# Order of weight loads in a hybrid DeltaNet block: the MLP ring's first slots issued after the projection's last slabs

### What does this kernel compute?

```python
# D_MODEL = SEQ = 1024, 4 DeltaNet heads of 128, 4 pool groups of 128, D_FF = 2816
h = rmsnorm(x, norm1_w)
proj = h @ w_in                       # columns: q, k, v, z, b, a, pools
o_a = gated_deltanet(proj[..., :c_q], proj[..., c_q:c_z], b, a, ...)   # uses z as a gate
o_b = multiscale_pool(proj[..., c_a:], pool_w, pool_b, pool_scale)
x = x + concatenate([o_a, o_b], -1) @ w_out
h = rmsnorm(x, norm2_w)
up = causal_dwconv(h @ w_up, ffn_conv_w) + ffn_conv_b
gate, val = split(up, 2, -1)
x = x + (silu(gate) * val) @ w_down
y = rmsnorm(x, final_norm_w)
```

### What does the change do?

Before, ring slot 0 was issued behind slab 13, slot 1 behind slab 15, slot 2 behind slab 17, and slots 3 and 4 behind slab 19. After, slots 0, 1 and 2 are issued behind slab 19, and slots 3 and 4 behind the last rows of `w_out`. Nothing else differs: sizes, tiles, waits and computation stay.

```diff
             sp.wait_ge(S["m_mm"], 3 * (HEADS - 1))
             sp.dma_start(wo[:, KT - 1:KT, :, :], w_out[:, KT - 1:KT, :, :]).then_inc(S["wo_last_in"], 16)
+
+            for g in range(len(RING_BEHIND), RING):
+                ffn(g)
 
             sp.wait_ge(S["m_mm"], 3 * HEADS)
             sp.dma_start(norm_row, final_norm_w.to_broadcast([P, D])).then_inc(S["norm_row_in"], 16)
...
-RING_BEHIND = (13, 15, 17, 19, 19)
+RING_BEHIND = (19, 19, 19)
```

### Where does the old version spend its time?

The page is one execution under the profiler, slowest core; times in us unless marked ns, Lnnn a source line. Parts: engine busy times, 40 slices in busy tenths (PEclk is TensorE's granted clock), DMA queues, the critical chain, the costliest instruction groups (busy, mean ns, idle before and its releaser), DMA issues.

```text
span 390.7 us, 7442 instructions; the slowest of 8 cores (383.6 to 390.7 us)
## 1 busy us (share of the span) xinstructions
PE 351.2 (90%) x2898; PEld 301.3 (77%) x2898; DVE 237.6 (61%) x534; ACT 178.3 (46%) x396; POOL 131.7 (34%) x133
## 2 busy tenths in 40 slices
PE   0699979999989999799969888997999999999993
PEld 0476858778667786678959766897999999999992
DVE  5999886868967679575855446442543344444433
ACT  2894367374534536225343232302644444444444
POOL 8403354192403542500120051000454444444441
PEclk9999998999999999999977999999999999999998
DMA  6941100105800031000692778500299999998201
GB/s 190 329 176 56 55 0 3 55 0 165 263 6 2 3 107 55 1 2 2 173 291 76 216 228 258 189 29 1 82 309 329 333 340 318 317 319 316 87 2 54
DMA packets 13170, 56.02 MB, mean 143 GB/s; under 512 B 1744, under 2 KB 3024, under 8 KB 10064
## 3 DMA queue, kind: packets, MB, share of 16 engines
q1 hardware_dynamic: 12848, 55.40, 43.3%
q10 hardware_dynamic: 288, 0.16, 0.2%
HBM read 55.03 MB, written 0.52 MB: 142 GB/s over the span
## 4 chain that ended last, share of the span: by engine, by line
PE 70%; DVE 16%; DMA 6%; issue 4%; ACT 3%; DVEq 0%; ACTq 0%
PE ps L1771 20%; PE ps L1396 17%; DMA stage<-in_w_in 4%; PE ps L1597 4%; PE ps L1749 2%; PE ps L1753 2%; PE ps L1751 2%; DVE kv L402 2%; PE ps L1555 2%; DMA t<-in_w_ba 2%; PE ps L1567 2%; PE ps L1451 2%; PE ps L1439 1%; PE ps L1471 1%; PE ps L1536 1%
## 5 line engine op out<-in xcount | busy, mean ns | idle before, releaser
L1771 PEld LDWEIGHTS ps<-kv,ring 128*128 128x128 f32 x704 | 82.1, 190 | 1.7
L612 POOL TENSOR_TENSOR slab_lo<-ring,slab_hi 128x1024 fp32r<-128x1024 f32 x22 | 52.0, 2365 | 91.3 <-ACT slab_hi L871 91.3
L1771 PE MATMUL ps<-kv,ring 128*128 128x130 f32 x704 | 82.3, 275 | 0.0
L1317 DVE SCALAR_TENSOR_TENSOR raw<-ps,cols,raw 128x128 f32<-128x128 f32 x88 | 30.9, 351 | 54.5 <-ACT raw L881 52.9
L1396 PE MATMUL ps<-xw_hi,slab_hi 128*128 128x512 f32 (+1 forms) x120 | 47.7, 398 | 0.0
L1396 PE MATMUL ps<-xw_hi,slab_lo 128*128 128x512 f32 (+1 forms) x120 | 47.6, 396 | 0.0
L1396 PE MATMUL ps<-xw_lo,slab_hi 128*128 128x512 f32 (+1 forms) x120 | 47.4, 395 | 0.0
L881 ACT ACTIVATE raw<-ps,cols 128x128 f32<-128x128 f32 x44 | 20.1, 458 | 35.4 <-PE ps L1771 35.4
L519 POOL TENSOR_TENSOR slab_lo<-stage,slab_hi 128x256 fp32r<-128x256 f32 x24 | 22.1, 952 | 35.5 <-ACT slab_hi L628 35.5
L1396 PE MATMUL ps<-xwn,stage 128*128 128x146 f32 x176 | 27.9, 305 | 5.5 <-DMA stage<-in_w_in 5.5
L1396 PEld LDWEIGHTS ps<-xwn,stage 128*128 128x128 f32 x176 | 25.6, 205 | 6.4 <-DVE z_all L1012 4.0
(11 more groups left out here) (302 smaller groups left out, 689.1 us busy)
## 6 DMA issues: line engine op xcount, KB each, us to landing
ring<-in_w_up SPq DMA_DIRECT2D x22, 1024.0 KB, 7.6
ring<-in_w_down SPq DMA_DIRECT2D x22, 512.0 KB, 8.7
stage<-in_w_in SPq DMA_DIRECT2D x20, 512.0 KB, 5.2
big<-in_xT SPq DMA_DIRECT2D x8, 512.0 KB, 12.0
big<-in_w_out SPq DMA_DIRECT2D x1, 2560.0 KB, 14.2
big<-in_w_out SPq DMA_DIRECT2D x1, 1024.0 KB, 7.0
xwn<-in_xT SPq DMA_DIRECT2D x1, 520.0 KB, 7.0
big<-in_w_out SPq DMA_DIRECT2D x1, 512.0 KB, 7.9
```

The costliest lines, as they stand in the source:

```text
L612: pool_.tensor_tensor(down_lo[:, g % 2, :], ring_down(g), down_hi[:, g % 2, :].bitcast(F32), ALU.subtract)\
L1317: dve.scalar_tensor_tensor(y, bank(up_bank(g, e))[:, LEAD - tap:WIN - tap], cols[:, c + LEAD - tap:c + LEAD - tap + 1], y, ALU.mult, ALU.add)\
L1771: last = pe.matmul(bank(up_bank(g, e))[:, 0:WIN], ring_up(g)[:, e, k, :], h2[:, k, :], start=(k == 0), stop=(k == KT - 1))
```

### How fast was the old version?

| what | value |
|---|---|
| time, median of 3 | 393.7 us |
| spans of the 8 cores | 383.6 to 390.7 us |
| PE busy | 351.2 us (90% of the span) |
| DVE, ACT, POOL busy | 237.6, 178.3, 131.7 us |
| slab into `stage`, issue to landing, min / median / max | 3.0 / 5.2 / 15.9 us |
| ring slot, `w_up` and `w_down`, issue to landing, median | 7.6 and 8.7 us |
| late rows of `w_out`, 1,024 KB and 512 KB, issue to landing | 7.0 and 7.9 us |
| PE waits for a slab in `stage`, from 170 us on | 5.5 us in 3 waits, longest 3.8 us |
| first and last MLP group, start of the up products | 274.9 us, about 5 us from group to group |

### What was predicted before the run?

TensorE was taken to bound the stretch where the change acts. From 393.7 us, 3.8 of waiting and 3 of half clock go, 1 for VectorE and 1 for w_out are added: 389.0 us, range 385.0 to 393.5.

### What happened to the run time?

New time over old: 0.9861, so faster.

The changed kernel takes 388.17 us (median of 4 runs, 386.96 to 389.67), the kernel before in the same comparison 393.77 us (393.34 to 394.39). The ratio is 0.9861, with a 95% interval of 0.982 to 0.9901. In the profiled execution, which took 389.67 us, the spans of the cores are 380.6 to 387.9 us, and the slowest is core 2. The medians given for the experiments are over all executions, also the one of each (5 of the 25 of the kernel before) in which one die ran slower at a lower clock, while the ratios leave those out.

A forecast was written before the change was run, and what follows sets the result against it.

The forecast's parts named there:

- The wait: Before slab 14 in the z and pool part: TensorE's 3.79 us of waiting goes, counted as 3.8 us gained.
- What stays: At the later slabs: slab 19 keeps a wait of 0.77 us; slab 18 was not behind a ring slot.
- The half clock: 200 to 210 us, behind the idle time: clock 0.50 returns to full on most cores, about 3 us gained.
- What comes back as waits for VectorE: Fill at full clock covers less of VectorE's latency, so 1 us of the gain returns as waits.
- The late rows of w_out: Loads issued at 246.9 us, now with 3 MB directly behind: 0 to 2 us lost, taken as 1 us.

### Why was the prediction right, and which of its terms missed?

**The main cause.** Before, the 1.5 MB of the first MLP ring slot stood in the DMA queue directly ahead of slab 14 (the third z slab of the projection; slabs 0 to 11 hold q, k and v), so that this slab took 6.1 to 9.5 us to land where it takes 3.2 to 3.7 us now. TensorE had other work for only about 6 us of that. It waited 2.3 us on the mean of the cores (3.8 us on the slowest), and on seven of the eight cores its clock was granted at half from within this wait or right behind it. With that one slot moved and nothing else the kernel took 389.0 us against 394.3 us (ratio 0.9883); with the change made and that one slot put back it took 394.1 us (ratio 1.0006). The Trainium skill, on its page "DMA: Bandwidth & Descriptors", section "Two DMAs through the same engine are not ordered", says that within one queue of one engine descriptors start in order but are pipelined. The slab's two landing times, 6.1 to 9.5 us behind the 1.5 MB and 3.2 to 3.7 us without them, agree with it.

**The wait: right.** The forecast was that 3.8 us of waiting for slab 14 go. TensorE's wait for this slab, 3.79 us on the slowest core, went to zero on every core. But 3.8 us was the figure of the slowest core; the mean was 2.3 us.

**What stays: right on the mean, not on the core that was read.** The forecast let the short waits for slabs 18 and 19 stand (the third and fourth pool slab). On core 5, from which it was read, they went too (0.94 and 0.77 us). On the mean of the cores they went only from 1.0 to 0.8 us.

**The half clock: right in kind, too small for the core that was read.** The forecast put 3 us on it. On core 5 the stretch from slab 13 to the MLP shrank from 90.5 to 83.1 us, by 7.5 us, and TensorE's busy time for the same 816 products in it from 79.0 to 74.7 us, so the slower clock had cost 4.3 us. The forecast had held the 62 products of the 10 us at half clock against the 92 of the next window. But that window has idle time of its own, between two heads; the changed kernel puts 103 products into the same 10 us, and 41 of 103 in 10 us are 4.0 us. On the mean of the cores the busy time fell from 78.4 to 75.2 us, by 3.2 us. That it is the idle time that takes the clock away was shown by giving TensorE 2.15 us of dummy products in place of a part of the wait: slab 14 came as late as before (6.1 to 9.9 us, 8.8 us on core 0), DMA was as full (1.01), and the clock was 1.00 on five of eight cores, where before it had fallen on seven. The two levels are 2.4 and 1.2 GHz. The Trainium skill, "TensorE: Matmul & The Clock Gate", section "What's actually happening", has the throttled state as the default that activity releases; the granted 0.50 behind the idle time and 1.00 in steady work agree.

**What comes back as waits for VectorE: too small.** The forecast took off 1 us. In the 30 us behind slab 13 TensorE waited 0.86 us for VectorE on core 5 before and 2.97 or 2.98 us on every core after, so 2.1 us came back there, and 2.3 us (4.8 to 7.1 us) over the whole stretch. On the mean of the cores it was 1.4 us (5.4 to 6.8 us). With full clock the products between the steps of the inverse and the chain no longer cover VectorE's steps.

**The late rows of w_out: this step failed.** The forecast charged 1 us because 3 MB now stand behind these two loads, which might then land up to 2 us later and make TensorE wait. They did land later, by 1.0 and 1.8 us on the mean of the cores (6.4 and 8.2 us against 5.5 and 6.4 us), but no core waits for them: TensorE first reads the one 1.8 to 3.4 us and the other 1.1 to 4.2 us after its landing. So the slack was enough, and the cost was 0. That the loads behind them caused the delay is not shown. With the first ring slot alone moved, and no ring load right behind these rows, they took 7.1 and 8.4 us.

**The sum.** The forecast was 393.7 - 3.8 - 3 + 1 + 1 = 389 us, the result 388.17 us. Its terms came from core 5. Measured there they are 5.5 us of slab waits and 4.3 us of clock gained, 2.3 us given back to VectorE, and nothing for w_out, which makes 393.7 - 5.5 - 4.3 + 2.3 = 386.2 us. On the mean of the eight cores 2.57 + 3.18 - 1.42 = 4.3 us were gained. The medians differ by 5.6 us, the two profiled executions (392.47 and 389.67 us) by only 2.8 us, so that the forecast came within 1 us of the median is in part luck. What it lacked is that another core becomes the slowest. In the profiled execution after the change that is core 2: it issued slab 13 at 189.8 us, 2.4 us later than core 5, and its stretch is 86.2 us where four cores need 83.0 to 83.1 us, with a wait of 1.98 us for slab 18 and a clock of 0.66 behind it. The four executions took 386.96, 387.01, 389.33 and 389.67 us, and the median lies between the two pairs.

**What did not matter.** The later ring slots between the slabs were harmless. With slot 1 still ahead of slab 16 (the first pool slab) that slab took 5.4 to 10.4 us, and TensorE didn't wait for it, because its products came some 13 us after its issue. Moving slots 3 and 4 alone gave 392.6 us against 394.3 us, 0.4%. Its cause stays open; what is seen is that slab 19, which then has no ring load right behind it, landed after 3.7 us on the mean instead of 4.4 us.

### What carries over to other kernels?

Ask of every large prefetch which small, soon-needed load is issued right behind it, and compare the time to its first use with its landing behind the large one: slab 14 had 6 us and needed up to 9.5, slab 16 had 13 us and bore the same delay without a wait. A wait of TensorE of two to four microseconds in a dense stretch costs about its own length again in clock: here the waits were 2.0 to 3.8 us on the seven cores where the clock fell, and TensorE was busy 77.9 to 79.4 us with the products that take 74.7 to 75.0 us at full clock, some 3 to 5 us more. A part of both comes back as waits for the engine that the products used to cover; price all three. Judge by the slowest core: dummy products during the wait kept the clock up on five cores of eight and brought only 0.3%. And before charging for a load that lands later, compare the delay with the time to its first use.

### What was not expected?

The length of the wait alone does not say whether the clock falls. With eight dummy products placed ahead of the wait for slab 14, core 1 still waited 1.82 us and its clock stayed at 1.00, while core 5 waited 1.71 us in the same execution and its clock fell to about 0.8. Before the change 1.96 us of waiting, on core 2, were followed by 0.50 over 5 us.

Slab 18 lands late on two cores after the change although nothing stands ahead of it in their queues: 4.6 and 4.8 us on cores 1 and 2, against 3.2 to 3.6 us on the others, and waits of 1.77 and 1.98 us. A possible cause is the traffic of the neighbouring core. Cores 0 and 3 began to load ring slots at 218.3 and 218.4 us and moved 365 and 377 GB/s from 220 to 230 us; cores 1 and 2 issued slab 18 at 218.3 and 219.1 us. But each of these times counts from the first instruction of its own core, and the traces don't show that the stretches coincide. The Trainium skill, "HBM Reference", section "Specifications (TRN2)", says that the two cores of a domain share its bandwidth, which would fit neighbours 0 and 1, and 2 and 3. No run separated this, so it is only argued. Together with the late issue of slab 13 on these two cores (188.95 and 189.75 us, against 185.6 to 188.5 us on the others) this wait sets the slowest core.
